# Moving four modulation pairs of a streaming encoder step from TensorE matvecs into VectorE quads, and reordering the mixer's end and the attention's start

## What was changed

The ring's matvecs end at block 39, so four `modulate` calls leave the output projection, and blocks 40 to 95 become fourteen quads. The first half's gate and up units keep five; the down projection gets three and a half, one quad per pair of units, and the second half begins with the last half of one. In the mixer, the last head's turn moves behind two more steps of the output projection. At the attention's start the first scores move ahead of part of a query projection; ScalarE takes one of VectorE's value evictions and loads its function table earlier; and the late heads' outputs get places that let GpSimd wait for scores rather than for the split of an earlier head.

```diff
-ADA_QUADS = 48
+ADA_QUADS = 40
-        o_place = [at("o_early", [P, T], key_at[0])] * 2 + [at("o_third", [P, T], key_at[2]), o_late[0]] + o_late
+        o_place = [at("o_early", [P, T], key_at[0])] * 2 + [at("o_third", [P, T], key_at[2])] + o_late + [o_late[0]]
...
-            load_pairs(U_O + 4, 7, 34)
+            load_pairs(U_O + 4, 3, 34)
+            load_pairs(U_O + 10, 4)
...
             for u in range(55, 63):
                 load_unit(u)
-                if u in (56, 59):
-                    load_quad(5 if u == 56 else 6, range(4))
+                if u in (56, 58, 61):
+                    load_quad((56, 58, 61).index(u) + 5, range(4))
                 spread_line(u - 55)
-            load_pairs(63, 1)
+            for u in range(63, 65):
+                load_unit(u)
+                if u == 63:
+                    load_quad(8, range(4))
...
-                    if 2 <= h <= 5:
-                        pool.wait_ge(lo_ready[A_O], (0, 0, 1, 1, 3, 4)[h])
+                    if 2 <= h <= 3:
+                        pool.wait_ge(lo_ready[A_O], 1)
+                    elif h >= 4:
+                        pool.wait_ge(sc_mm, 5 * h + 5)
...
-            project(U_OUT, 0, act[1], ready=(lo_ready[A_HN], 1), k1=5)
+            project(U_OUT, 0, act[1], ready=(lo_ready[A_HN], 1), k1=KT - 1)
             core_turn(H - 1)
-            project(U_OUT, 0, act[1], ready=(lo_ready[A_HN], 1), k0=5, k1=KT - 1)
-            project(U_OUT + 1, 0, act[1], k1=2)
+            project(U_OUT + 1, 0, act[1], k1=4)
             project(U_OUT, 0, act[1], ready=(lo_ready[A_HN], 1), k0=KT - 1)
-            project(U_OUT + 1, 0, act[1], k0=2)
+            project(U_OUT + 1, 0, act[1], k0=4)
             pe.wait_ge(mod_ready, 2)
-            modulate(12)
-            for p in range(1, 4):
-                project(U_OUT + 2 * p, 0, act[1])
-                project(U_OUT + 2 * p + 1, 0, act[1])
-                modulate(12 + p)
+            for u in range(2, 8):
+                project(U_OUT + u, 0, act[1])
...
                     project(f + 1, 0, act[BUF[a]], shift=1)
-                    if hf == 1:
-                        modulate_four(6)
                     def four_units(i):
                         for j in range(4):
                             project(f + 2 + j, i * 2, act[BUF[a]], shift=1)
+                            if hf == 1 and j == 0:
+                                modulate_four(8)
...
                     project(d + 1, 0, hid, nk=FH)
-                    modulate_four(4 + 7 * hf)
+                    modulate_four(4 + 9 * hf)
                     def down_pair(i):
                         project(d + 2, i, hid, nk=FH)
                         project(d + 3, i, hid, nk=FH)
+                        if hf == 0:
+                            modulate_four(5, i)
                     loop(pe, KT // 2 - 1, down_pair)
-                    if hf == 0:
-                        modulate_four(5)
...
                 if g == 0:
-                    query_part(2, 0, 24)
-                if g < 5 * H:
+                    query_part(2, 0, 9)
+                if g < 5 * H and g != 2:
                     att_scores(g)
+                if g == 0:
+                    query_part(2, 9, 24)
+                elif g == 1:
+                    att_scores(2)
...
             att_values_out(0)
+            sa.preload_act_table_set("natural_log_exp_and_others")
             att_values_out(1)
...
-            sa.preload_act_table_set("natural_log_exp_and_others")
...
-                tile(0, first=c0 == 0)
...
-                if q0 > 0:
-                    modulation_four(q0 - 1)
+                tile(0, first=c0 == 0, between=(lambda: quad_products(q0 - 1, KT // 2, KT)) if q0 > 0 else None)
...
-                quad_products(5 + n // 2, n % 2 * KT // 2, (n % 2 + 1) * KT // 2)
-                if n == 0:
-                    modulation_four(4)
+                quad_products(5 + n, 0, KT if n < 3 else KT // 2)
+                modulation_four(4 + n)
...
             residual(U_OUT, GATE_A, N_FFN0, [(A_FFN0, gain_of(1))])
-            modulation(40, 48, 3)
...
+            ve.wait_ge(quad_mod, 2)
             residual(U_FFN0 + 2 * FH, GATE_B, after=down_quads)
-            modulation_four(5)
-            hidden(FH, U_FFN0 + FFN_HALF, q0=7)
+            hidden(FH, U_FFN0 + FFN_HALF, q0=9)
...
-                for tt in (2, 3):
+                for tt in (2, 3) if nh == 0 else (2,):
```

More of the change, by code:

```diff
@@ L556, in _ @@
                 load_unit(u)
-                if u in (56, 59):
-                    load_quad(5 if u == 56 else 6, range(4))
+                if u in (56, 58, 61):
+                    load_quad((56, 58, 61).index(u) + 5, range(4))
                 spread_line(u - 55)
-            load_pairs(63, 1)
+            for u in range(63, 65):
+                load_unit(u)
+                if u == 63:
+                    load_quad(8, range(4))
             for n in range((FH - 1) // 2):
-                load_four(65 + 4 * n, 7 + n)
+                load_four(65 + 4 * n, 9 + n)
             for u in range(85, 93):
@@ L570, in load_head @@
                 if h == 0:
-                    sp.wait_ge(ada_mv, 16)
+                    sp.wait_ge(ada_mv, 12)
                     sp.wait_ge(unit_done, U_AK)
@@ L1116, in next_four @@
                             project(f + 6 + j, i * 2, act[BUF[a]], shift=1)
-                        modulate_four(7 * hf, i)
+                        modulate_four(9 * hf, i)
                     four_units(0)
@@ L1178, in _ @@
             pe.wait_ge(y0_ready, 2)
-            pe.wait_ge(mod_ready, 4)
+            pe.wait_ge(mod_ready, 3)
             norm_sums(N_KV)
@@ L1659, in _ @@
             hidden(FH, U_FFN0 + FFN_HALF)
-            sa.wait_ge(mod_ready, 4)
+            sa.wait_ge(mod_ready, 3)
             shift_hi(A_Q, LAYER)
@@ L1694, in att_values_out @@
                 sa.wait_ge(unit_done, U_AV + 4 * nh + 4)
-                for tt in (0, 1, 4):
+                for tt in (0, 1, 4) if nh == 0 else (0, 1, 4, 3):
                     r = slice(0, P) if tt < 4 else slice(TS, P)
@@ L1700, in att_values_out @@
                         last.then_inc(evac[0], 2)
-                last.then_inc(v_tail_lo, 1)
+                    elif tt == 3:
+                        last.then_inc(evac[1], 1)
+                    elif tt == 4:
+                        last.then_inc(v_tail_lo, 1)
             sa.wait_ge(rcol_ready, 1)
             att_values_out(0)
+            sa.preload_act_table_set("natural_log_exp_and_others")
             att_values_out(1)
@@ L1918, in modulation_four @@
                 ve.wait_ge(quad_mv, q + 1)
-                cols = quad_cols if q < 11 else rstd[:, 0:4 * 32]
+                cols = quad_cols if q < 13 else rstd[:, 0:4 * 32]
                 ve.transpose(cols, quad_rows).then_inc(quad_free, 1)
@@ L2020, in tile @@
                     tt_(hid[1][:, i, :], tmp[:, 5, :], hid[0][:, i, :].bitcast(F32), ALU.subtract).then_inc(hid_ready, 1)
-                tile(0, first=c0 == 0)
                 if q0 is None:
+                    tile(0, first=c0 == 0)
                     loop(ve, FH - 1, lambda i: tile(i + 1))
                     return
-                if q0 > 0:
-                    modulation_four(q0 - 1)
+                tile(0, first=c0 == 0, between=(lambda: quad_products(q0 - 1, KT // 2, KT)) if q0 > 0 else None)
                 for n in range((FH - 1) // 2):
@@ L2030, in hidden @@
                         tile(2 * n + 1 + j, between=lambda: quad_products(q0 + n, j * KT // 2, (j + 1) * KT // 2))
-                    if n > 0:
+                    if n + q0 > 0:
                         modulation_four(q0 + n - 1)
             def down_quads(n):
-                quad_products(5 + n // 2, n % 2 * KT // 2, (n % 2 + 1) * KT // 2)
-                if n == 0:
-                    modulation_four(4)
+                quad_products(5 + n, 0, KT if n < 3 else KT // 2)
+                modulation_four(4 + n)
             steps(ve.memset(tiny[:, :], 0.0))
@@ L2294, in _ @@
             hidden(0, U_FFN0, q0=0)
+            ve.wait_ge(quad_mod, 2)
             residual(U_FFN0 + 2 * FH, GATE_B, after=down_quads)
-            modulation_four(5)
-            hidden(FH, U_FFN0 + FFN_HALF, q0=7)
-            ve.wait_ge(quad_mod, 11)
+            hidden(FH, U_FFN0 + FFN_HALF, q0=9)
+            ve.wait_ge(quad_mod, 13)
             set_gain(3, LAYER + SH_B + 1)
             set_gain(2, LAYER + 1).then_inc(mod_ready, 1)
-            ve.wait_ge(mod_ready, 4)
+            ve.wait_ge(mod_ready, 3)
             shift_lo(A_Q, LAYER)
@@ L2304, in _ @@
             residual(U_FFN0 + FFN_HALF + 2 * FH, GATE_B, N_KV, [(A_KV, kv_gain), (A_Q, gain_of(2))],
-                     after=lambda n: modulation_four(11) if n == 0 else None)
+                     after=lambda n: modulation_four(13) if n == 0 else None)
             def kq_raw(c, u):
@@ L2387, in _ @@
                     kq_scale(H, tmp[:, 0, :])
```

(4 more changed lines are left out.)

## The computation

```python
for l in range(DEPTH):                                   # DEPTH = 2
    mod = jax.nn.silu(c) @ p['ada_w'][l] + p['ada_b'][l] # 1024 x 6144 for each layer
    sh1, sc1, g1, sh2, sc2, g2 = jnp.split(mod, 6, axis=-1)
    xm = _modulate(x, p['norm_g'][l, 0], sh1, sc1)
    if l < N_A_LAYERS:                                   # layer 0: mLSTM mixer, then w_out
        y, (C, n, m) = _mlstm_mixer(xm, ...)
    else:                                                # layer 1: differential attention, shared K and V
        y = _diff_attention(xm, k_all, v_all, ...)
    x = x + g1[:, None, :] * y
    xm = _modulate(x, p['norm_g'][l, 1], sh2, sc2)
    x = x + g2[:, None, :] * _swiglu(xm, p['ffn_w_gate'][l], p['ffn_w_up'][l], p['ffn_w_down'][l])
    if l == N_A_LAYERS - 1:
        new_k, new_v = _shared_kv(x, ...)
```

## The kernel as it stood

| what | value |
|---|---|
| median of three runs | 1488.84 us |
| the profiled execution's own time | 1489.46 us |
| its span | 1487.7 us |
| TensorE matmul, busy | 1451.8 us (98%) |
| VectorE, busy | 1014.4 us (68%) |
| GpSimd, busy | 755.9 us (51%) |
| ScalarE, busy | 420.2 us (28%) |
| TensorE in the chain that ended last | 88% |

### Profiler output for the unedited kernel

How to read it: one execution, slowest core, us unless ns; L and a number is a source line. 1 busy time by engine, 2 the same in 40 slices (tenths; PEclk the granted TensorE clock), 3 DMA queues, 4 the chain that set the end, 5 groups by cost and what they waited for, 6 DMA issues and landing times.

```text
span 1487.7 us, 29664 instructions
## 1 busy us (share of the span) xinstructions
PE 1451.8 (98%) x11460; PEld 1372.6 (92%) x11460; DVE 1014.4 (68%) x1857; ACT 420.2 (28%) x895; POOL 755.9 (51%) x512
## 2 busy tenths in 40 slices
PE   5999999999999999999999999999999999999999
PEld 4997898999999999999999777768999999999999
DVE  4897665457774367776677248886975779567698
ACT  4303454221110001112321137775321133111132
POOL 2445332455555455555544443565655556555554
PEclk9999999999999999999999999999999999999999
DMA  9473223434456344444222252220222232222222
GB/s 368 161 268 120 99 80 107 160 139 161 164 175 226 99 142 155 159 169 135 86 86 71 74 196 87 88 86 31 86 86 85 74 103 79 86 85 80 81 97 103
DMA packets 57533, 183.54 MB, mean 123 GB/s; under 512 B 6440, under 2 KB 9904, under 8 KB 57440
## 3 DMA queue, kind: packets, MB, share of 16 engines
q1 hardware_dynamic: 54528, 179.34, 35.2%
q10 hardware_dynamic: 2912, 2.92, 0.6%
HBM read 171.69 MB, written 10.55 MB: 123 GB/s over the span
## 4 chain that ended last, share of the span: by engine, by line
PE 88%; DVE 6%; issue 2%; DMA 1%; POOL 1%; ACT 1%; SPq 1%; ACTq 0%; POOLq 0%; DVEq 0%
PE psum L757 61%; PE psum L1033 7%; PE psum L823 7%; PE psum L1230 2%; DMA ada_first<-in_ada_w 1%; PE psum L1165 1%; PE psum L1322 1%; PE psum L1285 1%; PE psum L1039 1%; PE psum L768 1%; PE psum L1144 1%; DVE sc L2354 1%; DVE act_lo L1965 1%; PE psum L1272 1%; PE psum L971 1%
## 5 line engine op out<-in xcount | busy, mean ns | idle before, releaser
L640 POOL TENSOR_SCALAR w_hi<-raw 128x1024 fp32r<-128x1024 f32 (+1 forms) x168 | 191.7, 1141 | 582.1 <-PE psum L757 487.1
L644 POOL TENSOR_TENSOR w_lo<-raw,w_hi 128x1024 fp32r<-128x1024 f32 (+2 forms) x195 | 438.9, 2257 | 14.0
L757 PE MATMUL psum<-act_hi,w_hi 128*128 128x288 f32 (+1 forms) x1952 | 426.5, 299 | 0.5 <-DVE act_lo L2073 0.2
L757 PE MATMUL psum<-act_hi,w_lo 128*128 128x288 f32 (+1 forms) x1952 | 420.3, 297 | 0.0
L757 PE MATMUL psum<-act_lo,w_hi 128*128 128x288 f32 (+1 forms) x1952 | 420.3, 296 | 0.0
L757 PEld LDWEIGHTS psum<-act_hi,w_hi 128*128 128x128 f32 x1952 | 316.0, 190 | 6.4 <-issue 2.9
L757 PEld LDWEIGHTS psum<-act_hi,w_lo 128*128 128x128 f32 x1952 | 316.0, 189 | 0.0
L757 PEld LDWEIGHTS psum<-act_lo,w_hi 128*128 128x128 f32 x1952 | 315.6, 189 | 0.0
L757 PE MATMUL psum<-hid_both,w_hi 128*128 128x288 f32 x704 | 122.7, 296 | 0.0
L757 PEld LDWEIGHTS psum<-hid_both,w_hi 128*128 128x128 f32 x704 | 103.6, 189 | 0.8 <-issue 0.8
L1912 DVE SCALAR_TENSOR_TENSOR psum<-ada_quad,cst,psum 128x512 f32<-128x512 f32 x144 | 96.9, 748 | 0.0
(11 more groups left out here) (378 smaller groups left out, 2437.5 us busy)
## 6 DMA issues: line engine op xcount, KB each, us to landing
raw<-in_w_stream SPq DMA_DIRECT2D x153, 512.0 KB, 3.5
ada_quad<-in_ada_w SPq DMA_DIRECT2D x48, 512.0 KB, 4.5
raw<-in_w_down SPq DMA_DIRECT2D x32, 704.0 KB, 4.2
ada_ring<-in_ada_w SPq DMA_DIRECT2D x22, 512.0 KB, 5.0
ada_first<-in_ada_w SPq DMA_DIRECT2D x8, 1024.0 KB, 14.5
ada_more<-in_ada_w SPq DMA_DIRECT2D x10, 512.0 KB, 5.2
line_rep<-line SPq DMA_DIRECT2D x8, 352.0 KB, 4.6
line<-line_rep SPq DMA_DIRECT2D x8, 352.0 KB, 5.2
```

The costliest lines, as they stand in the source:

```text
L640: pool.tensor_scalar(hi, src, 1.0, 0.0, ALU.mult, ALU.add).then_inc(hi_split, 1)
L644: last = pool.tensor_tensor(lo[:, c:c + w], src[:, c:c + w], hi[:, c:c + w].bitcast(F32), ALU.subtract)
L757: last = mm(psum[:, b + half, 0:n_cols], weights[wp][:, k, :], parts[ap][:, k, half * HT:half * HT + n_cols], start=(k == 0 and n == 0), s ...
```

## Measured

The edit saved 0.62% of the run time.

The kernel after took 1480.82 us (median of six runs, 1480.70 to 1482.42). Against the kernel before, timed beside it (median of six runs 1490.54 us), the ratio is 0.9938, 95% interval [0.9924, 0.9952]: faster by about 9.2 us, between 7 and 11. The span of the profiled execution fell from 1487.7 to 1479.0 us, by 8.7 us.

The account below looks back on a forecast made before the run. The prediction took TensorE, busy 98% of the span, to bound the kernel. Gains of 3.0 (quads), 1.6 (mixer's end), 1.2 (attention's start) and 0.4 us (late heads) summed to 6.2 us, giving 1482.5 us, range 1479.0 to 1486.5.

Parts of the forecast that it names:

- The quads: Output projection loses four matvec pairs, 4.5 us of TensorE; two more quads cost 1.5 us; net gain 3.0 us.
- VectorE has room for a whole quad: Down projection: a quad with two residuals takes VectorE about 15 us, in a pair whose matmuls take TensorE 17.6 us.
- the quads' loads come in time: Quads' loads are issued two or three units ahead of need, so TensorE should not wait for them.
- The strongest rival: Quad with residuals over 17.6 us: TensorE waits some 3 us in three pairs, about 1492 us; no chance of its own.
- The mixer's end: Last turn's 2.25 us wait for ScalarE: two more steps, twelve matmuls, go in front and fill 1.6 us.
- The attention's start: Earlier scores and table load take about 1.2 us of the transposes' 3.5 us waits for VectorE and smaller waits beside.
- The late heads: In the attention, GpSimd's late heads start sooner but are mostly off the path: 0.4 us gain.

## Afterwards

### Why the prediction was right

The kernel got faster by about 9.2 us (ratio 0.9938, [0.9924, 0.9952]), because TensorE, which is busy 98% of the span, was given less to do and fewer waits, in four places that add up. Moving the four matvec pairs into two quads is a third of it: alone it measured 3.0 us. Most of the rest is three groups of short waits of TensorE that were filled or removed: reordering the mixer's end alone measured 2.8 us, new places for the late heads' outputs alone 1.3 us (interval 0 to 2.5), reordering the attention's start alone 1.5 us (0.1 to 2.8). The times of these two are near the noise; what shows them is that the waits are gone in their traces.

- *The quads, 3.0 us forecast as 4.5 us of matvecs less 1.5 us for two quads.* Right. With the quads alone the output projection got 4.7 us shorter and the first feed-forward 1.6 us longer, net 3.1, and 3.0 by the times (interval 1.8 to 4.3).
- *VectorE has room for a whole quad in each pair of down units, and the quads' loads come in time.* Right. With the change VectorE still waited 3.0 and 4.1 us for TensorE in such pairs, a pair took 18.35 us (17.6 and the quad's own matmuls), and TensorE had no wait from 300 to 860 us. The strongest rival, a quad with its residuals that outlasts the pair, so that PSUM banks come free late at some 3 us a pair and the kernel takes 1492 us, did not happen: VectorE had those 3 to 4 us to spare.
- *The mixer's end fills 1.6 us of a wait of 2.25 us.* Right: with that part alone the wait ahead of the turn fell to 0.40 us, by 1.85, and to 0.30 us with the whole change. The 0.25 us over the forecast mean little, since this wait was 1.65 to 2.25 us in four kernels that leave the turn in its place. The timed gain of 2.8 us has an interval from 1.5 to 4.2, which holds both 1.6 and 1.85; whether more than that is real stays open (below). What the forecast left out is that the new order also shortens the cover of GpSimd's next weight split: together with the removed matvecs this left TensorE a new wait of 0.62 us in the output projection, which neither part has alone.
- *The attention's start gives 1.2 us.* Right in size, by luck in part: the forecast took it from the 3.5 us that the transposes wait for VectorE and from smaller waits beside them, and with this part alone the transposes still waited 3.4. What went was one of the smaller waits, 1.0 us ahead of a query projection, and the stretch got 1.1 us shorter (1.5 by the times). It is 2.0 us shorter in the profile of the whole change; the other 0.9 us is a collision of VectorE with GpSimd that did not happen in that execution, nor in the one with the mixer's end alone, which changes nothing there.
- *The late heads are mostly off the path, 0.4 us.* This is the term that was too small. Behind GpSimd stood a chain to TensorE: GpSimd waited 8.7 us for VectorE's split of an earlier head, ScalarE waited 1.6 us for GpSimd before it could take the next head's output, and TensorE waited 1.7 us for ScalarE ahead of the heads' sums. With the new places alone the last two waits were gone and the heads' stretch was 1.4 us shorter (1.3 by the times). The row with the 1.7 us was among TensorE's waits of the kernel before; following its releaser back two steps would have priced the part.

So 6.2 us were forecast and about 9.2 measured, and the range held the measured time; that the forecast lay 3 us low is a miss in size, of which the late heads are 1.0. By the traces the four parts account for 3.1 + 1.85 + 1.4 + 1.1 = 7.5 us of the 8.7 by which the profiled span fell, and the wait for the weight split takes 0.6 back. Of what is left, 0.9 us is the collision that did not happen, and 1.2 us came before the mixer's first scores, where two kernels that touch only the attention were 0.6 and 0.7 us early as well. About 1.0 of these 1.2 us lies in the waits for the first data (in_small 6.6 and then 6.1 us, the first modulation weights 1.5 and 1.2, a gap without a releaser 2.1 and 1.9). Neither is shown to be the change's.

### What to carry to other kernels

Where one engine is busy nearly all the time, price a change by that engine's own rows: the interval between the neighbours of what is removed, the same for what is added, and each wait by name. Ask also what the removed work was covering: here the matvecs hid part of a weight split. Follow a wait's releaser back through engines that look idle, since an engine at 51% can still hold the one at 98% through a buffer that it frees late. A difference of one us in one profile is not yet the change's: look for the same difference in a kernel that does not touch that place.

### What the runs showed of the hardware that was not expected

A wait on TensorE can cost more than its length. After the 1.6 us wait ahead of the mixer's first states, the granted clock was 0.57 on the mean from 157 to 161 us with the mixer's end alone, at its lower level of 1.2 GHz for most of that, and 1.00 in the kernel before with the same wait; the sixteen score matmuls took 2.08 us there for 1.16, and the stage 1.5 us more (69.3 for 67.8). With the attention's start alone the same happened at the same place, and with the late heads alone it happened after the turn's wait of 1.95 us (a granted clock of 0.50 from 252 to 255 us). In the kernel before, the turn's wait of 2.25 us did not bring it on in the profiled execution, where the granted clock stayed at 1.00. Of the ten waits of 1.6 us or more that the six profiles have at these two places, three were followed by such a fall. So a wait shortened there may save a fall in some executions; that this is what the mixer's end gained beyond 1.85 us was not shown.

VectorE and GpSimd delay each other, and which one loses depended on who started first: 1.15 and 1.09 us for VectorE's two operations behind GpSimd's split, 0.55 and 0.75 ahead of it, with GpSimd's operation at 1.47 us instead of 1.05. In five of six traces the order of the starts told who lost; in the sixth they lie 0.01 us apart, VectorE's first, and VectorE took 1.59 us for 0.75. The Trainium skill's page "SBUF — State Buffer", section "Who interferes with whom", says that VectorE in a mode that uses both of its port pairs, or with two inputs in SBUF while GpSimd reads SBUF, contends with GpSimd for a shared pair, and that whoever issues first gets it for the whole instruction while the other blocks. The five traces agree that the order decides; a full block they do not show, since VectorE's first operation lost 0.60 us where GpSimd's ran on for 0.86 us after its start.
